# Up projection's last half in two pieces, first loads and state stores moved, sample's down products gathered

## The edit

The diff, cut to its core:

```diff
# ffn_up
+    ENDS = (slice(0, 3 * WIDTH), slice(3 * WIDTH, TOK))        # WIDTH is 412, TOK is 2056
...
# SyncE
-            sp.wait_ge(S["zero"], 4 + 4)
             for s in range(2):
                 sp.dma_start(w[s][:, :, :], wv[:, :, s * FF:s * FF + P]).then_inc(s_w[s], 16)
+            sp.wait_ge(S["zero"], 4 + 4)
...
+            sp.dma_start(outs["s_fconv"][:, 0, :], conv_state.rearrange("(b j) n -> b j n", j=2)[:, 1, :])\
+              .then_inc(S["state"], 16)
             store(NF - 2)
-            store(NF - 1)
-            for s in range(2):
+            def history(s):
                 sp.wait_ge(s_conv[s], 4 + NF)
                 o, cols = s * 32, slice(s * FF, (s + 1) * FF)
                 sp.dma_start(outs["p_fconv"][:, cols], rows[o:o + 2, :]).then_inc(S["state"], 16)
                 sp.dma_start(outs["s_fconv"][:, 1, cols], rows[o + 2:o + 2 + DEC, :]).then_inc(S["state"], 16)
-            sp.dma_start(outs["s_fconv"][:, 0, :], conv_state.rearrange("(b j) n -> b j n", j=2)[:, 1, :])\
-              .then_inc(S["state"], 16)
+            history(0)
+            for i, cols in enumerate(ENDS):
+                sp.wait_ge(S["res"], 4 + NF + i)
+                sp.dma_start(K.d_act[NF - 1, :, cols], acc[1][:, cols]).then_inc(s_st, 16)
+            history(1)
...
# VectorE: the loop runs NF - 1 times with half(n, 0), half(n, 1) as before; then
+            half(NF - 1, 0)
+            last_half(NF - 1, 1)
...
+            def last_half(n, s):
+                tap = [taps[:, i, s, n:n + 1] for i in range(4)]
+                lead = s * 32
+                dve.wait_ge(s_st, 4 + n * 16)
+                for cols in ENDS:
+                    closing = cols.stop == TOK
+                    wait_for(n, s, 5 if closing else 4)           # 4: all groups but the last are copied
+                    lo, hi = cols.start, min(cols.stop, SEQ)
+                    a, t = acc[s][:, lo:hi], acc[s][:, SEQ:]
...                                                               # the same three taps on a (and on t when closing)
+                    dve.tensor_tensor(acc[1][:, cols], acc[0][:, cols], acc[1][:, cols], ALU.mult).then_inc(S["res"], 1)
# ffn_down
# ScalarE
-                if k == 0:
+                if k == 3:
                     act.wait_ge(s_sa, 16)
                     act.activation(sah[:, :, :], sa[:, :, :], ACT.Copy).then_inc(s_sah, 1)
# GpSimd
-                if t == 0:
+                if t == 3:
                     pool.wait_ge(s_sah, 1)
                     pool.tensor_tensor(sal[:, :, :], sa[:, :, :], sah[:, :, :].bitcast(F32), ALU.subtract).then_inc(s_sal, 1)
# TensorE: sample rows are left out of the steps; after the steps of the first token group of each half:
+                        if g == 0 and k == CH - 1:
+                            pe.wait_ge(s_sal, 1)
+                            free(o * PER)
+                            for f in range(NF):
+                                last = products(p_y[o * PER % BANKS], DEC, f, sah[:, f, :], sal[:, f, :])
                         last.then_inc(s_mm, 1)
```

More of the change, by code:

```diff
@@ L21 @@
 from contextlib import ExitStack, contextmanager
+import itertools
 import math
@@ L898, in _ @@
                 sp.dma_start(outs["s_fconv"][:, 1, cols], rows[o + 2:o + 2 + DEC, :]).then_inc(S["state"], 16)
-            sp.dma_start(outs["s_fconv"][:, 0, :], conv_state.rearrange("(b j) n -> b j n", j=2)[:, 1, :])\
-              .then_inc(S["state"], 16)
+            history(0)
[3 more added lines that the diff above has]
+            history(1)
             sp.wait_ge(S["state"], 4 + 80)
-            sp.wait_ge(s_st, 4 + NF * 16)
+            sp.wait_ge(s_st, 4 + NF * 16 + 16)
         @block.tensor
@@ L1012, in _ @@
             step = Steps(dve, S["step"])
-            with dve.Fori(0, NF) as n:
-                step.enter(n, 4, NF)
-                for s in range(2):
[L1016 to L1032, removed]
@@ new lines, in wait_for, with half @@
+            def wait_for(n, s, groups=5):
+                dve.wait_ge(S["free"], 8 + n * 10 + s * 5 + groups)
+                if groups == 5:
+                    dve.wait_ge(S["hist"], 4 + n * 2 + s + 1)
+            def half(n, s):
+                tap = [taps[:, i, s, ds(n, 1)] for i in range(4)]
+                a, t, lead = acc[s][:, 0:SEQ], acc[s][:, SEQ:], s * 32
+                wait_for(n, s)
+                if s == 0:
+                    dve.wait_ge(S["res"], 4 + n)
+                else:
+                    dve.wait_ge(s_st, 4 + n * 16)
+                dve.tensor_scalar(a, pre[s][:, 0:SEQ], tap[0], tap[3], ALU.mult, ALU.add)
+                step.link(dve.tensor_scalar(t, p_x[s][:, 0, 0:PAST:2], tap[0], tap[3], ALU.mult, ALU.add))
+                dve.scalar_tensor_tensor(out=a, in0=pre[s][:, 1:SEQ + 1], scalar=tap[1], in1=a, op0=ALU.mult, op1=ALU.add)
+                step.link(dve.scalar_tensor_tensor(out=t, in0=p_x[s][:, 0, 1:PAST:2], scalar=tap[1], in1=t,
+                                                   op0=ALU.mult, op1=ALU.add))
+                dve.tensor_copy(rows[lead:lead + 2 + DEC, ds(n * P, P)], p_x[s][lead:lead + 2 + DEC, 1, :])
+                dve.scalar_tensor_tensor(out=a, in0=pre[s][:, 2:SEQ + 2], scalar=tap[2], in1=a, op0=ALU.mult, op1=ALU.add)
+                dve.scalar_tensor_tensor(out=t, in0=pre[s][:, SEQ + 2:], scalar=tap[2], in1=t, op0=ALU.mult, op1=ALU.add)\
+                   .then_inc(s_conv[s], 1)
@@ new lines, in last_half @@
+            def last_half(n, s):
+                tap = [taps[:, i, s, n:n + 1] for i in range(4)]
+                lead = s * 32
+                dve.wait_ge(s_st, 4 + n * 16)
+                for cols in ENDS:
[3 more added lines that the diff above has]
+                    a, t = acc[s][:, lo:hi], acc[s][:, SEQ:]
+                    link = dve.tensor_scalar(a, pre[s][:, lo:hi], tap[0], tap[3], ALU.mult, ALU.add)
+                    if closing:
+                        link = dve.tensor_scalar(t, p_x[s][:, 0, 0:PAST:2], tap[0], tap[3], ALU.mult, ALU.add)
+                    step.link(link)
+                    link = dve.scalar_tensor_tensor(out=a, in0=pre[s][:, lo + 1:hi + 1], scalar=tap[1], in1=a, op0=ALU.mult, op1=ALU.add)
+                    if closing:
+                        link = dve.scalar_tensor_tensor(out=t, in0=p_x[s][:, 0, 1:PAST:2], scalar=tap[1], in1=t, op0=ALU.mult, op1=ALU.add)
+                        dve.tensor_copy(rows[lead:lead + 2 + DEC, n * P:(n + 1) * P], p_x[s][lead:lead + 2 + DEC, 1, :])
+                    step.link(link)
+                    link = dve.scalar_tensor_tensor(out=a, in0=pre[s][:, lo + 2:hi + 2], scalar=tap[2], in1=a, op0=ALU.mult, op1=ALU.add)
+                    if closing:
+                        dve.scalar_tensor_tensor(out=t, in0=pre[s][:, SEQ + 2:], scalar=tap[2], in1=t, op0=ALU.mult, op1=ALU.add)\
+                           .then_inc(s_conv[s], 1)
+                        dve.wait_ge(s_conv[s], 4 + n + 1)
+                    else:
+                        step.link(link)
+                        dve.wait_ge(S["silu"], 4 + n + 1)
+                    dve.tensor_tensor(acc[1][:, cols], acc[0][:, cols], acc[1][:, cols], ALU.mult).then_inc(S["res"], 1)
@@ L1033, in _ @@
+            with dve.Fori(0, NF - 1) as n:
+                step.enter(n, 4, NF - 1)
+                for s in range(2):
+                    half(n, s)
                 dve.wait_ge(s_conv[1], 4 + n + 1)
@@ L1170, in _, with products, free @@
         def _(pe):
+            def products(bank, m, f, hi, lo):
+                pe.matmul(bank[0:m, :], hi, wh[:, f, :], start=(f == 0), stop=False)
+                pe.matmul(bank[0:m, :], hi, wl[:, f, :], start=False, stop=False)
+                return pe.matmul(bank[0:m, :], lo, wh[:, f, :], start=False, stop=(f == NF - 1))
+            def free(i):
+                if i >= BANKS:
+                    pe.wait_ge(s_y, i - BANKS + 1)
             for o in range(2):
@@ L1180, in _ @@
                             for i in tiles(o, g):
[L1181 to L1193, removed]
+                                if rows_of(i)[1] == DEC:
+                                    continue
+                                if f == 0:
+                                    free(i)
+                                q = slice((i % PER - 1) % TG * P, ((i % PER - 1) % TG + 1) * P)
+                                last = products(p_y[i % BANKS], P, f, ah[b][:, f % 2, q], al[b][:, f % 2, q])
+                        if g == 0 and k == CH - 1:
[3 more added lines that the diff above has]
+                                last = products(p_y[o * PER % BANKS], DEC, f, sah[:, f, :], sal[:, f, :])
                         last.then_inc(s_mm, 1)
```

## The program it belongs to

```python
h = rms_norm(x, norm_ffn[l])
u, ffn_buf = causal_dwconv(jnp.einsum('btd,df->btf', h, w_up[l]), ffn_buf, ffn_conv_w[l])   # 3 taps
gate, up = jnp.split(u + ffn_conv_b[l], 2, axis=-1)                                         # 2 x 2816 channels
x = x + jnp.einsum('btf,fd->btd', jax.nn.silu(gate) * up, w_down[l])
```

## Baseline

| what | us |
|---|---|
| median of three runs | 4493.49 |
| lowest and highest | 4490.5 and 4498.58 |
| the profiled execution, its own time | 4479.46 |
| its span in the profile | 4478.2 |
| PE busy in it (share of the span) | 3913.8 (87%) |
| DVE, ACT, POOL busy | 2178.8, 1549.6, 653.2 |

### Profiler output for the unedited kernel

How to read it: one execution, slowest core, us unless ns; L and a number is a source line. 1 busy time by engine, 2 the same in 40 slices (tenths; PEclk the granted TensorE clock), 3 DMA queues, 4 the chain that set the end, 5 groups by cost and what they waited for, 6 DMA issues and landing times. The chain is left out here.

```text
span 4478.2 us, 52241 instructions
## 1 busy us (share of the span) xinstructions
PE 3913.8 (87%) x19882; PEld 3191.5 (71%) x19882; DVE 2178.8 (49%) x4270; ACT 1549.6 (35%) x2446; POOL 653.2 (15%) x530
## 2 busy tenths in 40 slices
PE   7778887898859877888888887989999999979999
PEld 4445454455448556787777776889999999958787
DVE  5528988988953485333433333344444444420200
ACT  2115555665735323333333332132222222221211
POOL 0000000000000003222222220011111111124443
PEclk9889998999969678798998888999999999989999
DMA  2242221121142201110111004312121111154433
GB/s 93 73 113 69 56 60 49 53 64 34 47 143 84 63 9 46 42 35 27 44 36 30 22 9 158 114 40 57 38 57 38 51 43 46 39 179 150 127 119 108
DMA packets 286955, 298.53 MB, mean 67 GB/s; under 512 B 33711, under 2 KB 231215, under 8 KB 281738
## 3 DMA queue, kind: packets, MB, share of 16 engines
q1 hardware_dynamic: 271278, 256.80, 19.9%
q0 software_dynamic: 2112, 20.97, 1.2%
q10 hardware_dynamic: 13376, 18.25, 1.2%
HBM read 202.15 MB, written 94.10 MB: 66 GB/s over the span
## 5 line engine op out<-in xcount | busy, mean ns | idle before, releaser
L530 PE MATMUL chan_p_g<-ht,chan_w 128*128 128x412 f32 (+1 forms) x1760 | 676.5, 528 | 63.2 <-ACT chan_flat L578 34.1
L935 PE MATMUL up_p_g<-ht_high,up_wh 128*128 128x412 f32 (+1 forms) x1760 | 617.4, 351 | 0.1
L935 PE MATMUL up_p_g<-ht_low,up_wh 128*128 128x412 f32 (+1 forms) x1760 | 615.3, 350 | 0.0
L935 PE MATMUL up_p_g<-ht_high,up_wl 128*128 128x412 f32 (+1 forms) x1760 | 615.1, 350 | 0.0
L530 PEld LDWEIGHTS chan_p_g<-ht,chan_w 128*128 128x128 f32 x1760 | 341.9, 197 | 309.3 <-issue 229.2
L956 ACT ACTIVATE up_pre<-up_p_g 128x412 f32<-128x412 f32 (+1 forms) x220 | 113.2, 515 | 738.0 <-PE up_p_g L935 738.0
L1334 ACT ACTIVATE chan_signed<-chan_sc,chan_trial 128x512 bf16<-128x512 f32 (+6 forms) x224 | 304.9, 1361 | 148.5 <-DVE chan_trial L1389 127.8
L935 PEld LDWEIGHTS up_p_g<-ht_high,up_wh 128*128 128x128 f32 x1760 | 331.5, 188 | 1.7 <-POOL up_wl L992 0.5
L935 PEld LDWEIGHTS up_p_g<-ht_low,up_wh 128*128 128x128 f32 x1760 | 331.4, 188 | 1.2
L935 PEld LDWEIGHTS up_p_g<-ht_high,up_wl 128*128 128x128 f32 x1760 | 331.1, 188 | 0.5
L1024 DVE TENSOR_SCALAR up_acc<-up_pre,up_taps 128x2048 f32<-128x2048 f32 x44 | 59.3, 1347 | 557.4 <-ACT up_pre L956 557.4
(11 more groups left out here) (557 smaller groups left out, 7127.5 us busy)
## 6 DMA issues: line engine op xcount, KB each, us to landing
down_a<-scratch_act SPq DMA_DIRECT2D x88, 512.0 KB, 3.7
scratch_act<-up_acc SPq DMA_DIRECT2D x22, 1028.0 KB, 5.2
up_w<-in_w_up SPq DMA_DIRECT2D x44, 512.0 KB, 6.4
chan_iq<-scratch_iq SPq DMA_DIRECT2D x28, 512.0 KB, 7.2
scratch_qkv<-chan_acc SPq DMA_DIRECT2D x12, 1028.0 KB, 4.6
mid_raw<-scratch_qkv SPq DMA_DIRECT2D x16, 768.0 KB, 5.4
chan_w<-in_w_in SPq DMA_DIRECT2D x22, 512.0 KB, 4.5
proj_x<-in_x_prompt SPq DMA_DIRECT2D x16, 512.0 KB, 3.6
```

The lines of the kernel that those rows point to most:

```text
L530: last = pe.matmul(p_g[u % BANKS][:, 0:cols.stop - cols.start], weights[:, k, :], K.ht[:, k, cols], start=(k == 0), stop=(k == KD - 1))
L935: last = pe.matmul(p_g[u][:, 0:cols.stop - cols.start], wp[s][:, k, :], hp[:, k, cols], start=(k == 0 and m == 0), stop=(k == KD - 1 and m ...
```

## Forecast, written ahead of the run

TensorE was taken to bound both phases, idle once for 33.14 us between up and down. Savings there of 3.7 + 3.9 + 1.5 = 9.1 us gave 4484 us, range 4477 to 4491 us.

## On the chip

| | before | changed |
|---|---|---|
| median of ten runs, us | 4493.18 | 4483.26 |
| lowest and highest, us | 4485.91 and 4498.58 | 4473.29 and 4490.43 |
| the profiled execution, its own time, us | 4479.46 | 4490.29 |
| its span in the profile, us | 4478.2 | 4489.1 |

What follows compares the result with a forecast made beforehand.

Steps and rivals of the forecast that it cites:

- VectorE's work behind the last copy of up: End of up: with the last half in two pieces, the first starts one group earlier; saves about 3.7 us.
- The tail from the last multiply to down's first load: Between up and down: state copy and one half's history stored early, smaller last store; tail about 5.2 us, saving about 3.9 us.
- The start of down: Down's first product no longer waits for the sample's low part, only for the first prompt part; saves about 1.5 us.
- The earlier weight loads at the start of up: Start of up: worth nothing, as the transpose of the taps and later loads hold that start.
- The feared loss: Down's first group: steps 1.36 us shorter; if loads or splits can't follow, TensorE waits up to 15 us, time near 4499 us.

## Looking back

### Why the prediction was right

The kernel became faster by 9.9 us (4493.18 to 4483.26 us, ratio 0.9967 to 0.9988) because TensorE's one wait between the two feed-forward phases, up and down, shrank from 33.1 us to 22.7 us. That is the main cause. Nothing else in these phases moved by more than 0.3 us: TensorE stayed busy for 511 us from down's first product to its last in both kernels. From the last write of the phase ahead of up to the end, the changed kernel took 1551.14 us and the kernel before 1560.95 us. With one part of the change undone at a time, this stretch took 2.8 to 9.5 us more than with the whole change, and the wait was 2.1 to 9.0 us longer. The prediction was 4484 us, from three savings in that wait, 9.1 us together; the trace shows 10.4 us. That the median came within 1 us of 4484 us is partly luck: its gain is known only to 5 to 15 us.

- *VectorE's work behind the last copy of up, 3.7 us saved, as the last half in two pieces starts a column group earlier.* It was 4.10 us. With the last half put back into one piece, the work took 9.83 us instead of 6.24 us, so 3.6 us are the pieces'. The other 0.5 us the prediction had not seen: the last half now stands behind the loop, and there its first operation started 0.3 us sooner behind the copy and the rest ran 0.2 us shorter, with one piece too. The gate half's first operation, the same code inside and behind the loop, started 0.89 and 0.56 us after its copy's start. Why a loop costs this is not shown. The estimate by columns was close: the pieces took 5.5 and 4.7 us, put at 5.6 and 4.6 us. The prediction said that the first ends about a microsecond after the last copy, where its own figures give 1.5 us; it ended 1.1 us after. Pieces aren't free: one tap over 2048 columns takes 2.35 us, over 1236 and 812 columns 1.51 + 1.06 = 2.57 us. The Trainium skill, "VectorE: DVE Perf Modes", section "The TRN2 errata", says that an operation that reads SBUF pays a fixed cost per instruction; the 0.22 us more for the same columns agrees.
- *The tail from the last multiply to down's first load, 3.9 us saved.* It was 4.41 us. The prediction put the tail at 5.2 us; 4.74 us were measured. It credited two things at once, the early state stores and the shorter last store, and gave no size to either. With the state stores alone put back the tail was 7.56 us, with the whole store alone put back 6.17 us, against 4.74 us with both and 9.15 us with neither. So the places of the stores are worth 2.8 to 3.0 us and the smaller store 1.4 to 1.6 us, and the two add up. The small store counts in two ways: it lands sooner (2.9 us instead of 4.2 us), and where small stores stand behind it, the last three of them took 2.62 us to issue instead of 4.20 us. The Trainium skill, "DMA: Bandwidth & Descriptors", section "Anatomy of one DMA", gives a transfer a fixed cost of about 2 us beside the part that goes by bytes (stated there for transfers issued from GpSimd). The landings here, from SyncE's queue, 2.9 us for 410 KB and for 618 KB, 4.2 us for 1028 KB, agree in that time falls far less than bytes; that 410 and 618 KB took the same does not follow from such a sum.
- *The start of down, 1.5 us saved, as the first product need not wait for the sample's low part.* It was 1.91 us. Of this, 1.55 us is that wait, as predicted: the first product started 1.60 us after the prompt's part was ready before, and 0.05 us after it now. With the sample's products put back it waited 1.3 us again. The other 0.36 us is that the prompt's part was ready 11.65 us after the first load instead of 12.01 us, which is no more than traces differ: in all six it was ready after 11.65 to 12.43 us. With all of up put back, down's gain alone was 1.4 us of the wait.
- *The earlier weight loads at the start of up, nothing.* TensorE's wait there was 10.5 us before and 10.6 us after.
- *The feared loss: steps six products shorter, and loads or splits that can't follow, 15 us.* It didn't come. The second step of down begins once its activations' low part is there; that part was ready at 3975.61 us and the step's first product started at 3977.64 us; no wait of TensorE is left in down but the first.

What the prediction missed is 1.3 us in the sizes of its terms, all the same way: 0.5 us from the code behind the loop, which it did not have, 0.5 us of a tail that it put too long, and 0.4 us by which the first loads happened to be quicker. That is well under the 13 to 17 us by which runs of one kernel differ.

### What to carry to other kernels

Where one phase must end before the next begins, list what is issued last, not what is largest: two fifths of this gain came from the tail of stores, most of that from moving small state stores ahead of the last large one. Cut such a wait at events that both traces have, and compare the parts: from trace to trace the same part differed here by less than 0.1 us (VectorE's work) to 0.8 us (first load until the prompt's part is ready), where whole runs differ by 15 us. The first product of a phase should need only what lands first; here a load of 88 KB that landed last had been made its condition.

### What else the runs showed of the hardware

ScalarE's queue took 4.45 us to issue one 512 KB weight load in the changed kernel, and 3.98, 3.75 and 4.00 us in the three others that gather the sample's products; where ScalarE first waits for the sample's 88 KB to land, the same issue took 0.37 or 0.38 us. In the changed kernel:

```profile
3966.53 4.45 ACTq L1166 DMA_DIRECT2D down_w<-in_w_down  x1
...
3971.03 1.06 ACT L1177 ACTIVATE down_wh<-down_w 128x1024 fp32r<-128x1024 f32 x1 [3.45 <-issue]
...
3973.11 2.50 POOL L1209 TENSOR_TENSOR down_al<-down_a,down_ah 128x1024 fp32r<-128x1024 f32 x1 [3.11 <-ACT down_ah L1183]
...
3977.64 0.39 PE L1218 MATMUL down_p_y<-down_wh,down_ah 128*128 128x512 f32 x1
```

ScalarE's next split then started 3.45 us late by that row, and used up slack that TensorE had: the second step's low part was ready at 3973.11 + 2.50 = 3975.61 us, and its first product came at 3977.64 us, so about 2 us were left. That the issue waits behind the sample's load, still on its way in the same queue, fits the timing: in the four traces it ended 0.8 to 0.9 us before that load landed (11.7 to 11.9 us after its own issue). But no run took that load away or moved it, so it is not shown. Here an issue on ScalarE's queue so held up ScalarE's own computing.

TensorE's first products of down ran at half the later pace, 0.43 us apart and then 0.23 us: nine of them before, after 33.1 us of idle time, and ten in the changed kernel, after 22.7 us. The granted clock was 0.50 (1.2 GHz) over the first nine in both kernels and 1.00 (2.4 GHz) behind them. A wait ten microseconds shorter gave nothing back there.
